# Slot steps moved and shortened, Silu's table called for early, and separate waits for silu and product

## The diff under test

The slot steps (`spots`, which gives GpSimd the row numbers for the scatter) are rewritten with fewer operations and moved ahead of `gathered` on VectorE; two memsets of PSUM banks and their semaphore are dropped. ScalarE scales the token rows ahead of `gathered` instead of behind the fourth split. ScalarE runs one Silu on a single column behind the exponential of the gates, its result unused. TensorE's step 1 waits for `act_sil` ahead of the gate chunks and for `act_done` ahead of the up chunks, where it waited for `act_done` ahead of both. `places` takes over what the slot steps no longer write.

```diff
-                    if not prologue:
-                        pe.wait_ge(S["act_done"], steps(1 if j == 1 else j - 1))
+                    if j > 1:
+                        pe.wait_ge(S["act_done"], steps(j - 1))
                     for w in range(2):
+                        if j == 1:
+                            pe.wait_ge(S["act_done" if w else "act_sil"], steps(1))
...
             act_e.activation(g2[:, :, 0:1], g2[:, :, 1:2], ACT.Exp).then_inc(S["g_exp"], 1)
+            act_e.activation(e8[:, 0:1], half_neg[:, 0:1], ACT.Silu)
...
                     if c == 0:
-
-                        act_e.wait_ge(S["y_zero"], 1)
                         act_e.wait_ge(S["y_saved"], e * 16 + 16 * NE * p)
...
                 for c in range(1 if p == 0 else 0, SPL):
                     split_expert(p, 0, c)
+                if p == 0:
+                    act_e.wait_ge(S["hg_done"], NT)
+                    act_e.wait_ge(S["perm_done"], 1)
+                    for t in range(NT):
+                        act_e.activation(hs_rows[:, t, :], hn[:, t, :], ACT.Copy, scale=rstd[:, 6 + t:7 + t])\
+                            .then_inc(S["rows_scaled"], 1)
                 for b in range(2):
                     gathered(p * NE + 1, b)
...
                     split_expert(p, 0, c + SPL)
-                    if c == 0 and p == 0:
-                        act_e.wait_ge(S["hg_done"], NT)
-                        for t in range(NT):
-                            act_e.activation(hs_rows[:, t, :], hn[:, t, :], ACT.Copy, scale=rstd[:, 6 + t:7 + t])\
-                                .then_inc(S["rows_scaled"], 1)
...
             def spots():
 
                 for t in range(NT):
-                    m = dve.tensor_scalar(first8[:, t, :], cst(C_IO8, 8), idf[:, t, 0:1], None, ALU.is_equal)
+                    m = dve.tensor_scalar(first8[:, t, :], cst(C_IO8, 8), choice(0, t), None, ALU.is_equal)
                 link(m)
-                slot4 = slot_of.rearrange("p (c t) -> p c t", c=2)
-                for c, one in enumerate((first8, second8)):
-                    link(dve.tensor_tensor(spot8[:, :, :], one[:, :, :], rank[:, :, 0:8], ALU.mult))
-                    link(dve.tensor_reduce(slot4[:, c, :], spot8[:, :, :], axis=AX.X, op=ALU.add))
-                link(dve.tensor_copy(in_last.rearrange("p (c t) -> p t c", c=2), idf[:, :, 0:2]))
-                link(dve.tensor_scalar(row_of, in_last, float(P), float(P - 1), ALU.mult, ALU.add))
-                link(dve.tensor_tensor(row_of, row_of, slot_of, ALU.add))
+                both = misc[:, 180:212].rearrange("p (c t e) -> p c t e", c=2, t=NT)
+                link(dve.tensor_tensor(spot16, both, rank[:, :, 0:8].unsqueeze(1).to_broadcast([P, 2, NT, 8]),
+                                       ALU.mult))
+                link(dve.tensor_reduce(slot_of.rearrange("p (c t) -> p c t", c=2), spot16, axis=AX.X, op=ALU.add))
+                dve.scalar_tensor_tensor(row_of, expert_of, float(P), slot_of, ALU.mult, ALU.add)
                 link(dve.tensor_scalar(held, slot_of, 1.0, None, ALU.is_ge))
-                link(dve.tensor_scalar(slot_of, slot_of, float(P + 1), None, ALU.is_lt))
-                link(dve.tensor_tensor(held, held, slot_of, ALU.mult))
-                link(dve.tensor_tensor(slot_of, row_of, cst(C_ROW, 4), ALU.subtract))
+                link(dve.scalar_tensor_tensor(held, slot_of, float(P + 1), held, ALU.is_lt, ALU.mult))
+                link(dve.scalar_tensor_tensor(slot_of, row_of, float(P - 1), cst(C_ROW, 4), ALU.add, ALU.subtract))
                 link(dve.tensor_tensor(slot_of, slot_of, held, ALU.mult))
-                link(dve.scalar_tensor_tensor(slot_of, slot_of, float(-P), cst(C_ROW, 4), ALU.add, ALU.add))
-                dve.tensor_copy(spot[:, :], slot_of).then_inc(S["spot_done"], 1)
+                dve.scalar_tensor_tensor(spot[:, :], slot_of, float(-P), cst(C_ROW, 4), ALU.add, ALU.add)\
+                    .then_inc(S["spot_done"], 1)
...
                 permutation(0)
                 split_expert(p, 0, 0)
                 split_expert(p, 0, 1)
+                spots()
                 if p == 0:
-                    for b in (4, 5):
-                        m = dve.memset(bank[b][:, :], 0.0)
-                    m.then_inc(S["y_zero"], 1)
                     dve.wait_ge(S["total_ps"], 1)
...
                     split_expert(p, 0, c + SPL)
-                    if c == 0:
-                        spots()
```

More of the change, by code:

```diff
@@ L261, in build @@
         second8 = misc[:, 196:212].rearrange("p (t e) -> p t e", t=NT)
-        spot8 = misc[:, 212:228].rearrange("p (t e) -> p t e", t=NT)
+        spot16 = misc[:, 332:364].rearrange("p (c t e) -> p c t e", c=2, t=NT)
         row_of = misc[:, 256:260]
@@ L265, in build @@
         held = misc[:, 264:268]
-        in_last = misc[:, 268:272]
+        expert_of = misc[:, 268:272]
         weight_of = misc[:, 272:276]
@@ L277, in build @@
             Zi_done xy_ps xy_done u_ps vn_done w_ps wT_done s_ps S_done o_ps silu_g og_done act_sil
-            act_done aT_hi aT_lo lg_ps lg_done g_exp route_done rank_ps perm_done g_ps y_zero y_done
+            act_done aT_hi aT_lo lg_ps lg_done g_exp route_done rank_ps perm_done g_ps y_done
             permT_ps permT_done permc_done sc_ps sc_add a_tr total_ps hg_done flag_done out_done y_saved yg_in
@@ L1894, in _, with choice @@
             link(m)
-            idf = t24
-            link(dve.tensor_copy(idf[:, :, 0:2], idx8[:, :, 0:2]))
+            link(dve.tensor_copy(expert_of.rearrange("p (c t) -> p t c", c=2), idx8[:, :, 0:2]))
+            def choice(c, t):
+                return expert_of[:, c * NT + t:c * NT + t + 1]
             for t in range(NT):
-                m = dve.tensor_scalar(second8[:, t, :], cst(C_IO8, 8), idf[:, t, 1:2], None, ALU.is_equal)
+                m = dve.tensor_scalar(second8[:, t, :], cst(C_IO8, 8), choice(1, t), None, ALU.is_equal)
             link(m)
             for t in range(NT):
-                m = dve.scalar_tensor_tensor(lg[:, t, :], cst(C_IO8, 8), idf[:, t, 0:1], second8[:, t, :],
+                m = dve.scalar_tensor_tensor(lg[:, t, :], cst(C_IO8, 8), choice(0, t), second8[:, t, :],
                                              ALU.is_equal, ALU.add)
@@ L1962, in places @@
             def places():
                 w4 = weight_of.rearrange("p (c t) -> p c t", c=2)
-                link(dve.tensor_scalar(in_last, in_last, float(NE - 1), None, ALU.is_lt))
-                link(dve.tensor_tensor(held, held, in_last, ALU.mult))
+                link(dve.scalar_tensor_tensor(held, expert_of, float(NE - 1), held, ALU.is_lt, ALU.mult))
                 link(dve.tensor_copy(w4.rearrange("p c t -> p t c"), g2[:, :, 2:4]))
                 link(dve.tensor_tensor(weight_of, weight_of, held, ALU.mult))
-                link(dve.tensor_tensor(row_of, row_of, held, ALU.mult))
@@ L1970, in places @@
-                dve.tensor_copy(place[:, :], row_of).then_inc(S["place_done"], 1)
+                dve.scalar_tensor_tensor(place[:, :], row_of, float(P - 1), held, ALU.add, ALU.mult)\
+                    .then_inc(S["place_done"], 1)
             def add_rows(i, p):
```

## What the kernel has to compute

```python
def swiglu(h, w_gate_up, w_down):
    gt, up = jnp.split(h @ w_gate_up, 2, axis=-1)
    return (jax.nn.silu(gt) * up) @ w_down

def moe_swiglu(h, w_router, w_gate_up, w_down):
    t = h.reshape(B * S, D)
    logits = (t @ w_router).astype(F32)
    top_v, top_i = lax.top_k(logits, TOP_K_EXPERTS)
    gates = jax.nn.softmax(top_v, axis=-1)
    combine = jnp.sum(jax.nn.one_hot(top_i, N_EXPERTS, dtype=F32) * gates[..., None], axis=1)
    out = jnp.zeros_like(t)
    for e in range(N_EXPERTS):
        out = out + combine[:, e:e + 1].astype(t.dtype) * swiglu(t, w_gate_up[e], w_down[e])
    return out.reshape(B, S, D)
```

## Baseline

| what | value |
|---|---|
| median of 3 runs | 1506.93 us (1506.75 to 1507.65) |
| the profiled execution: its time, its span | 1507.05 us, 1505.2 us |
| TensorE matmul busy | 1454.1 us, 97% |
| VectorE, ScalarE busy | 1189.5 us (79%), 977.7 us (65%) |
| share of TensorE in the chain that ended last | 91% |
| mean granted clock of TensorE | 0.988 of full speed |

### Profiler output for the unedited kernel

The page is one execution under the profiler, slowest core; times in us unless marked ns, Lnnn a source line. Parts: engine busy times, 40 slices in busy tenths (PEclk is TensorE's granted clock), DMA queues, the critical chain, the costliest instruction groups (busy, mean ns, idle before and its releaser), DMA issues.

```text
span 1505.2 us, 20115 instructions
## 1 busy us (share of the span) xinstructions
PE 1454.1 (97%) x7495; PEld 1237.2 (82%) x7495; DVE 1189.5 (79%) x991; ACT 977.7 (65%) x839; POOL 65.6 (4%) x43
## 2 busy tenths in 40 slices
PE   7997999999998879999999999999999999999998
PEld 7886879999887768888888888888888888888886
DVE  4857666555668378898888888888888888888997
ACT  4744244544556457777777777777777777777774
POOL 1020000000022020000000000000000000000300
PEclk9998999999999989999999999999999999999999
DMA  9570135555554169999999999999999999999994
GB/s 340 176 265 1 57 112 185 178 175 202 181 183 152 43 205 385 393 366 385 393 374 368 396 382 362 395 384 363 397 390 359 389 392 371 374 395 368 382 393 188
DMA packets 198820, 444.15 MB, mean 295 GB/s; under 512 B 7234, under 2 KB 29988, under 8 KB 198644
## 3 DMA queue, kind: packets, MB, share of 16 engines
q1 hardware_dynamic: 196004, 433.79, 79.3%
q0 software_dynamic: 2768, 9.72, 1.8%
HBM read 431.43 MB, written 12.06 MB: 295 GB/s over the span
## 4 chain that ended last, share of the span: by engine, by line
PE 91%; DVE 5%; ACT 2%; issue 1%; DMA 0%; SPq 0%; POOL 0%; DVEq 0%; ACTq 0%
PE bank L529 28%; PE bank L531 28%; PE bank L530 28%; PE bank L768 2%; PE bank L1009 2%; DVE w_lo L1407 2%; PE bank L515 1%; DMA raw<-in_e_w_in_dram 0%; PE bank L960 0%; ACT w_hi L1083 0%; PE bank L952 0%; DVE h L1978 0%; DVE att_s L1485 0%; ACT arena L1299 0%; ACT x_hi L1107 0%
## 5 line engine op out<-in xcount | busy, mean ns | idle before, releaser
L1407 DVE TENSOR_TENSOR w_lo<-raw,w_hi 128x2048 fp32r<-128x2048 f32 x402 | 920.2, 2298 | 210.2 <-ACT w_hi L1083 209.7
L1083 ACT ACTIVATE w_hi<-raw 128x2048 fp32r<-128x2048 f32 x402 | 770.6, 1918 | 306.9 <-PE bank L531 304.2
L529 PE MATMUL bank<-w_hi,x_hi 128*128 128x512 f32 x1120 | 444.4, 397 | 9.0 <-DVE arena L1996 4.4
L531 PE MATMUL bank<-w_lo,x_hi 128*128 128x512 f32 x1120 | 437.5, 391 | 0.0
L530 PE MATMUL bank<-w_hi,x_lo 128*128 128x512 f32 x1120 | 436.7, 390 | 0.0
L529 PEld LDWEIGHTS bank<-w_hi,x_hi 128*128 128x128 f32 x1120 | 210.9, 188 | 52.2 <-DVE w_lo L1407 4.8
L531 PEld LDWEIGHTS bank<-w_lo,x_hi 128*128 128x128 f32 x1120 | 210.7, 188 | 45.0
L530 PEld LDWEIGHTS bank<-w_hi,x_lo 128*128 128x128 f32 x1120 | 211.1, 189 | 41.4
L529 PE MATMUL bank<-w_hi,a_hi 128*128 128x512 f32 x536 | 209.0, 390 | 0.3 <-DVE w_lo L1407 0.2
L530 PE MATMUL bank<-w_hi,a_lo 128*128 128x512 f32 x536 | 208.6, 389 | 0.0
L531 PE MATMUL bank<-w_lo,a_hi 128*128 128x512 f32 x536 | 208.6, 389 | 0.0
(11 more groups left out here) (326 smaller groups left out, 902.1 us busy)
## 6 DMA issues: line engine op xcount, KB each, us to landing
raw<-in_o_exp_w_gate_up_dram SPq DMA_DIRECT2D x224, 1024.0 KB, 8.6
raw<-in_o_exp_w_down_dram SPq DMA_DIRECT2D x112, 1024.0 KB, 8.3
raw<-in_e_ffn_w_gate_up_dram SPq DMA_DIRECT2D x22, 1024.0 KB, 5.0
raw<-in_e_w_in_dram SPq DMA_DIRECT2D x14, 1024.0 KB, 12.5
raw<-in_o_w_qkv_dram SPq DMA_DIRECT2D x12, 1024.0 KB, 5.1
raw<-in_e_ffn_w_down_dram SPq DMA_DIRECT2D x11, 1024.0 KB, 4.9
x_rows_dram<-gain POOLq DMA_DIRECT2D x2, 2304.0 KB, 12.2
raw<-in_e_w_out_dram SPq DMA_DIRECT2D x4, 1024.0 KB, 5.0
```

Of the source, the lines that this page charges most:

```text
L529: pe.matmul(dst, lhs[0], rhs[0], start=first, stop=False, skip_group_check=True)
L531: return pe.matmul(dst, lhs[0], rhs[1], start=False, stop=final, skip_group_check=True)
L1083: act_e.activation(w_hi[:, k % SPL, :], raw[:, k % RAW, :], ACT.Copy).then_inc(S["hi_done"], 1)
L1407: dve.tensor_tensor(w_lo[:, k % SPL, :], raw[:, k % RAW, :], w_hi[:, k % SPL, :].bitcast(f32), ALU.subtract).then_inc(S["lo_done"], 1)
```

## A guess before measuring

The prediction took TensorE, busy 97% of the span, to bound the kernel. It summed 3.65 + 2.25 - 0.75 = 5.15 us saved, giving 1501.8 us, range 1500.6 to 1504.2.

## Measured

New time over old: 0.9961, so close to no change.

The changed kernel takes 1501.48 us (median of 8 runs, 1500.11 to 1502.70) against 1507.53 us (median of 8, 1506.75 to 1511.14): a ratio of 0.9961, 95% interval 0.9951 to 0.9971, so 0.39% faster and 6.05 us between the medians. The profiled execution has a span of 1499.8 us against 1505.2, which is 5.4 us less.

What follows compares the result with a forecast made beforehand.

Steps and rivals of the forecast that it cites:

- The hole ahead of step 1: TensorE before expert 0's second step: waiting for Silu alone, it idles 0.77 us instead of 4.42, saving 3.65.
- The clock: TensorE's restart behind that idle stretch: after only 0.8 us idle the clock stays high, saving 2.25 us more.
- The slot steps in front: VectorE ahead of x_lo: ten steps replace shorter memsets, TensorE's 1.50 us idle grows to about 2.3, costing 0.75.
- The clock in front: TensorE before expert 0's first chunks: if the longer idle stretch lowers the clock, some 2.4 us return, giving 1504.2.
- The row writes: Scattered writes among chunk loads: could delay a chunk 5.2 us, plus 2.4 restart, ending at 1509.4; slower given 0.03.
- One for one: Start of the expert layer: TensorE's losses there shift everything behind equally, as it shows no waits from 570 to 1450 us.

## Looking back

### Why the prediction was right

It forecast 1501.8 us (1500.6 to 1504.2), 5.15 us less, and 1501.48 was measured; the profiled span fell by 5.4 us and the medians by 6.05. In the stage itself, from the start of expert 0's gather on TensorE to the first transposes of the product in step 1 (the second of the expert's seven), the time fell from 27.55 to 22.07 us, 5.48 less. That the forecast came within 0.3 us is partly luck: one term of its sum was too large by 0.4 us, and the kernel before took 1507.53 us beside the changed one and not the 1506.93 from which the forecast started.

- **The hole ahead of step 1: 3.65 us forecast, 3.65 measured.** TensorE idled 4.42 us there, waiting for the product silu × up, and the prediction said that it would wait 0.77 us for Silu alone. It waits 0.77. That TensorE waited for the product where it needed only Silu is the main cause: with nothing but the two waits taken apart, in the kernel before, the stage fell by 5.03 us (2.84 from the hole, 2.19 from the clock) and the time to 1502.42 us, ratio 0.9969 (0.9956 to 0.9981). The first two chunks of step 1 (gate) write only the bank that Silu reads; the bank that the product reads is needed two chunks later. The product itself is needed one chunk later, by the transposes: with the waits alone taken apart it ended at 556.35 us and they started at 556.49.
- **The clock: 2.25 us forecast, 2.19 measured.** Behind the long hole the granted clock was 0.50, the 1.2 GHz level, and the twelve matmuls of the next chunk took 5.04 us; behind the short one it stays at 1.00, the 2.4 GHz level, and they take 2.85. So about two fifths of the gain is not the wait but the slow restart behind it.
- **The slot steps in front: 0.75 us forecast as a loss, 0.36 measured.** The ten slot steps now run on VectorE ahead of x_lo, the low part of expert 0's tokens, for which TensorE's first chunk waits. This term was mis-sized. The forecast put the steps at an estimated 1.9 us, about 1.0 more than the memsets in their place, and took off 0.2 us in which VectorE had idled there. To the start of what follows, the steps took 1.78 us against 0.93 for the memsets. They also began 0.18 us sooner behind the split ahead of them than the memsets had, and x_lo was issued 0.07 us before the end of the last of the three short steps that make a flag in between, where it started 0.22 us behind that end before. From the gather's start to the first chunk it is 7.29 or 7.30 us in the five profiled executions with the steps in front, and 6.93 to 6.95 in the three without.
- **The row scaling in front: not in the sum.** ScalarE now scales the token rows ahead of x_hi, the high part. In the profiled execution of the changed kernel x_hi started 0.40 us behind the gather's end (539.16 against 538.76), in the kernel before 0.03. By an estimate it cost nothing there: x_lo starts 0.63 us behind x_hi in the kernel before, which makes 539.79, and the slot and flag steps held it until 539.84 anyway.
- **The clock in front: no fall forecast, none seen.** TensorE's idle stretch ahead of the expert's first chunk grew from 1.50 to 1.89 us and not to 2.3, and the chunks behind it ran at 1.00.
- **The row writes: feared, and they did not hold up TensorE in the stage.** The prediction's strongest way to slower was that the rows which GpSimd scatters to DRAM would delay a chunk load by 5.2 us. The four scatters start at 540.12 us instead of 551.11, and the DMA share of the window from 547 to 552 us is 0.99, but TensorE's waits between 540 and 565 us are the two that are named above, 1.89 and 0.77.
- **One for one: nearly.** The prediction held that what TensorE gains in the stage reaches the end whole, as the kernel before shows no wait of TensorE between 570 and 1450 us. From the first transposes to the end it is 944.2 us before and 944.4 after, and TensorE now waits 0.6 us for a split (a chunk's remainder, made by VectorE) at 1432 us, where ScalarE had to wait for chunk loads.

How the parts share the gain: they overlap. The separate waits alone give 5.03 us of the stage. The moves alone (slot steps and row scaling moved, table early, one wait) leave 2.35 us of idling and give 3.9 us in two of three profiled executions of that kernel and 2.3 in the third, in which the clock fell; its time was 1504.60 us, ratio 0.9984 (0.9975 to 0.9994). The slow restart can be saved by either, so it is counted in both. In one execution without the early table the stage was 0.53 us longer: Silu ended later by the part of the load that the fourth chunk did not cover. The Trainium skill (ScalarE: Activation LUTs, "What ACT_TABLE_LOAD costs") puts a switch of tables at about 1283 ns for the load plus some 1380 ns of draining. The trace of the kernel before agrees with the load, 1.28 us. It shows no such second part: the load starts 0.01 us behind the activation ahead of it (547.36 + 3.70, then 551.07), and Silu 0.02 us behind the load (551.07 + 1.28, then 552.37). Here the measurement counts.

Left open: what the row scaling's move is worth by itself, and how far the waits behind the stage depend on the change. In the six profiled executions of kernels with the moves TensorE waits 0.2 to 2.1 us for splits between 1350 and 1450 us; in the two without them it does not wait there. Between 1415 and 1450 us ScalarE waits 2.6 us for chunk loads before and 4.6 after. No run varies the loads alone, so the cause is not shown. The rest of the span lies between 943.9 and 946.2 us over the eight profiled executions and does not follow these waits in order.

### What to carry to other kernels

When a wait covers several buffers, ask which of them the next instruction writes: wait for the reader of that one alone, and put the other wait ahead of the instruction that needs it. Price a hole on TensorE with its restart: here, where the clock fell, it cost 1.6 to 2.2 us more. And when work is moved out of one critical stretch, look at what it now stands in front of: with the waits apart, the shortened slot steps cost 0.37 us of the stage in front and nothing where they had been (one execution, whose whole time, 1501.96 us, shows no difference).

### What the runs showed of the hardware

The same idle stretch of TensorE can be followed by either level of the granted clock. One of 2.35 us, in the same program, left it at 1.00 in two executions and was followed by 0.50 in the third; the chunk behind it took 2.85 and 2.87 us, and 4.44. One of 2.69 us, ahead of the small matmuls that rank the tokens, stands in all eight profiled executions. Behind it the clock was 0.50 in six and 1.00 in two, the changed kernel's among them; first before, then after:

```profile
531.39 0.61 PE L939 MATMUL bank<-misc,consts 128*128 128x16 f32 x2 [2.69 <-DVE misc L1901]
531.74 0.40 PE L939 MATMUL bank<-misc,consts 128*128 128x16 f32 x2 [2.69 <-DVE misc L1905]
```

Stretches of 0.76 to 1.96 us ahead of the weight chunks were followed by 1.00 in every profiled execution, that of 4.42 by 0.50. So for the stretches of 2.35 and 2.69 us the length alone does not decide. Whether this sets the spread of a kernel's times is not shown: the kernel with the stretch of 2.35 us spread over 4.2 us in 10 runs, the changed kernel over 2.6 in 8 and the one with separate waits alone over 1.1 in 6, but the kernel before, with its one long hole, over 3.1 in 15 and over 4.4 in another 8.
